# Conformer convolution as Toeplitz blocks on TensorE, with the layer norm's variance taken about a centre of six tiles

### What is the reference?

```python
a, g = split(h @ w_in + b_in, 2)          # (256, 1024) each
u = a * sigmoid(g)
c[t, d] = b_dw[d] + sum(w_dw[i, d] * u[t - 30 + i, d] for i in range(31))   # depthwise, causal
c = layer_norm(c) * ln_g + ln_b           # over the 1024 channels, eps 1e-5
y = silu(c) @ w_out
```

### Which lines change?

The depthwise convolution on TensorE becomes a product with banded (Toeplitz) blocks. A block of 64 channels is laid out as 128 rows, even tokens in 64 of them and odd tokens in the other 64 (ScalarE copies u so), and one matmul of 128 x 128 over 128 columns applies one delay of two tokens. Ten delays cover 19 taps (tiles 0 to 4), twelve cover 23 (tiles 5 to 7); VectorE does the other 12 or 8. The blocks are built on the host and loaded by DMA, 16 blocks of 128 x 1280 or 128 x 1536 floats, into a ring of four. GpSimd's taps and the ScalarE-made diagonals are gone, and the conv_in weights are split by VectorE alone. VectorE adds the result out of PSUM in four pieces per tile.

The layer norm takes its mean by matmuls with a matrix of 1/1024, which give it on all partitions. After six tiles, a centre (8/6 of their partial mean) is formed; GpSimd and VectorE subtract it, ScalarE squares, TensorE sums, and the variance is corrected by the square of mean minus centre. Besides, the small w2 weights load later, on ScalarE's queue, and two temporaries share other buffers.

```diff
-CONV_PE_LAST = 20
-CONV_PE, CONV_POOL = 12, 4
+CONV_DELAYS = [10] * 5 + [12] * 3
+CONV_RING = 4
+CONV_MOST = 6
-POOL_SHARE = ("w_in", "wkv_x", "conv_in")
+POOL_SHARE = ("w_in", "wkv_x")
...
+            def load_toeplitz(b):
+                if b == 0:
+                    kept(sp, "down0", 3)
+                if b >= CONV_RING:
+                    sp.wait_ge(S["conv_pe"], b - CONV_RING + 1)
+                s = b % CONV_RING
+                width = CONV_DELAYS[b // 2] * P
+                sp.dma_start(toep_ring[s][:, 0:width], dram["conv_toep"][b][:, 0:width]).then_inc(S[f"toep{s}_in"], 16)
...
             for n in range(RAW_SLOTS, len(ORDER)):
+                k = n - conv_unit - RAW_SLOTS - SPLIT_SLOTS
+                if k == 0:
+                    for b in range(CONV_RING):
+                        load_toeplitz(b)
+                if CONV_RING // 2 <= k < KT:
+                    load_toeplitz(2 * k)
+                    load_toeplitz(2 * k + 1)
                 load(n)
...
             def convolve(k):
-                for i in range(n_pe):
-                    pe.wait_ge(S["conv_diag"], TAPS_BEFORE[k] + i + 1)
-                    m = mm(bank[:, 0:T], ring[:, i * P:(i + 1) * P], u[:, k, i:i + T], i == 0, i == n_pe - 1)
-                m.then_inc(S["conv_pe"], 1)
+                for half in range(2):
+                    b = 2 * k + half
+                    toep, out = toep_ring[b % CONV_RING], bank[:, half * P:(half + 1) * P]
+                    pe.wait_ge(S[f"toep{b % CONV_RING}_in"], 16 * (b // CONV_RING + 1))
+                    for d in range(delays):
+                        m = mm(out, toep[:, d * P:(d + 1) * P], phases[:, b, d:d + P], d == 0, d == delays - 1)
+                    m.then_inc(S["conv_pe"], 1)
+
+            def conv_mean(k):
+                pe.wait_ge(S["conv_done"], k + 1)
+                out = banks[4][:, 0:T] if k < CONV_MOST else banks[4][:, T:2 * T]
+                m = mm(out, const("ones_d"), convt[:, k, :], k == 0, k in (CONV_MOST - 1, KT - 1))
...
             def conformer():
-                    if n >= 5 and n % 2 == 1:
-                        conv_sums((n - 5) // 2)
+                    if n >= 3:
+                        conv_mean(n - 3)
                     if n >= 2:
                         convolve(n - 2)
                 convolve(6)
-                conv_sums(2)
+                conv_mean(5)
                 convolve(7)
+                for p in range(CONV_MOST // 2):
                     pe.wait_ge(S["conv_squared"], p + 1)
+                    conv_variance(2 * p)
+                    conv_variance(2 * p + 1)
+                conv_mean(6)
+                pe.wait_ge(S["conv_squared"], CONV_MOST // 2 + 1)
+                conv_variance(6)
+                conv_mean(7)
+                pe.wait_ge(S["conv_squared"], CONV_MOST // 2 + 2)
+                conv_variance(7)
...
+            def conv_add(k):
+                last_step()
+                dve.wait_ge(S["conv_pe"], 2 * k + 2)
+                for half in range(2):
+                    rows = slice(half * HALF, (half + 1) * HALF)
+                    for phase in range(2):
+                        src = banks[5 + k % 3][phase * HALF:(phase + 1) * HALF, half * P:(half + 1) * P]
+                        dst = convt[rows, k, phase:T:2]
+                        m = dve.tensor_tensor(dst, src, dst, ALU.add)
+                m.then_inc(S["conv_done"], 1)
...
             def conv_norm():
+                dve.wait_ge(S["conv_done"], KT)
+                dve.wait_ge(S["conv_centre"], 1)
+                dve.tensor_tensor(tiles(squares)[:, last, :], convt[:, last, :], centre, ALU.subtract).then_inc(S["conv_last_centred"], 1)
                 dve.wait_ge(S["conv_mean"], 1)
+                step.add(dve.tensor_scalar(off, most, 1.0 - KT / CONV_MOST, None, ALU.mult))
+                step.add(dve.tensor_tensor(off, off, rest, ALU.add))
+                step.add(dve.tensor_tensor(mean, off, centre, ALU.add))
+                step.add(dve.tensor_tensor(off_sq, off, off, ALU.mult))
+                dve.wait_ge(S["conv_centred"], CONV_MOST // 2 + 1)
+                subtract(0)
+                subtract(1)
                 dve.wait_ge(S["conv_squares_summed"], 1)
+                dve.scalar_tensor_tensor(out=var, in0=banks[2][:, 0:T], scalar=LN_EPS, in1=off_sq, op0=ALU.add,
+                                         op1=ALU.subtract).then_inc(S["conv_var"], 1)
+                subtract(2)
+                subtract(3)
                 dve.wait_ge(S["conv_root"], 1)
+                step.add(dve.reciprocal(inverse, root))
...
                     conv_in(n)
+                    if n < 7:
+                        low(unit + n + 3)
                     if n >= 2:
                         conv_taps(n - 2)
-                    low(unit + n + 3)
+                        conv_add(n - 2)
...
                 conv_norm()
+                low(unit + 10)
...
+            def conv_centred():
+                centre = conv_th[:, 0:T]
+                pool.wait_ge(S["conv_centre"], 1)
+                for p in range(CONV_MOST // 2):
+                    pool.tensor_tensor(tiles(squares)[:, two(p), :], convt[:, two(p), :],
+                                       centre.unsqueeze(1).broadcast_to([P, 2, T]), ALU.subtract).then_inc(S["conv_centred"], 1)
+                pool.wait_ge(S["conv_done"], KT - 1)
+                pool.tensor_tensor(tiles(squares)[:, KT - 2, :], convt[:, KT - 2, :], centre, ALU.subtract).then_inc(S["conv_centred"], 1)
...
+            def conv_phases(k):
+                for half in range(2):
+                    rows = slice(half * HALF, (half + 1) * HALF)
+                    act.wait_ge(S["conv_u"], k + 1)
+                    for phase in range(2):
+                        m = act.activation(phases[phase * HALF:(phase + 1) * HALF, 2 * k + half, U_PAD // 2:],
+                                           u[rows, k, U_PAD + phase:U_PAD + T:2], ACT.Copy)
+                m.then_inc(S["conv_phases"], 1)
```

More of the change, by code:

```diff
@@ L34 @@
 CONV_TAPS = 31
-CONV_PE_LAST = 20
-CONV_PE, CONV_POOL = 12, 4
+CONV_DELAYS = [10] * 5 + [12] * 3
+CONV_WIDTH = max(CONV_DELAYS) * P
+CONV_PE = 2 * min(CONV_DELAYS) - 1
+CONV_BLOCKS = D // HALF
+CONV_RING = 4
+CONV_MOST = 6
 NSA_HEADS, NSA_GROUPS, NSA_DIM = 16, 4, 64
@@ L64 @@
     ("norm_final_g", KT), ("norm_mix_2", 2 * KT), ("norm_ffn_2", 2 * KT), ("conv_b_in", 2 * KT),
-    ("conv_w_dw", CONV_TAPS * KT), ("conv_b_dw", KT), ("ln_g", KT), ("ln_b", KT),
+    ("conv_w_dw", (CONV_TAPS - CONV_PE) * KT), ("conv_b_dw", KT), ("ln_g", KT), ("ln_b", KT),
     ("q_gain", 1), ("k_gain", 3), ("cmp_b1", 2), ("cmp_pos", 2 * CMP_BLOCK), ("b_i", 1), ("b_f", 1),
@@ L76 @@
 C32 = [("ident", P), ("ones", P), ("half_cols", 2), ("rotate", P), ("pick", ML_HEADS * P),
-       ("cmp_seen", NT * CMP_W), ("inv_freq", 1), ("head_rows", NSA_R)]
+       ("cmp_seen", NT * CMP_W), ("inv_freq", 1), ("head_rows", NSA_R), ("ones_d", P)]
 C16 = [("ident16", P), ("distance", 2 * P), ("slopes", ATT_HEADS * P), ("causal", P),
@@ L206 @@
 SIGNALS = """
-vecs_in consts_in positions_in mem_in x0_in x1_in x2_in x3_in slot0_in slot1_in slot2_in slot3_in w1_in stored
+vecs_in consts_in positions_in mem_in x0_in x1_in x2_in x3_in slot0_in slot1_in slot2_in slot3_in w1_in w2_in toep0_in toep1_in toep2_in toep3_in stored
 weights_hi weights_lo weights_lo_pool half_done lin_done lin_read_dve lin_read_act
@@ L218 @@
 twice_gain twice_squared twice_summed twice_inverse twice_root twice_diag twice_spread twice_rows
-conv_gate conv_u conv_diag conv_pe conv_pool conv_out_of conv_done conv_sums conv_mean_diag conv_mean
-conv_centred conv_squared conv_squares_summed conv_inverse conv_root conv_root_diag conv_root_spread
+conv_gate conv_u conv_phases conv_pe conv_done conv_most conv_mean conv_centre conv_last_centred conv_less_mean
+conv_centred conv_squared conv_squares_summed conv_var conv_root
 conv_scaled conv_silu conv_hi conv_lo
@@ L257, in build @@
         c16 = sb("c16", C16_N, BF16)
-        w2 = sb("w2", 2 * P)
         small = sb("small", SMALL)
@@ L321, in build @@
         gate_rows = sb("gate_rows", 7 * T, F32, mix_scope)
-        gm2 = sb("gm2", 2 * T, F32, mix_scope)
+        gm_end = sb("gm_end", T, F32, mix_scope)
         G = slice(0, ML_HEADS)
@@ L365, in build @@
         conv_act = Operand("conv_act", KT, conf_scope)
-        diag_ring = [sb(f"conv_diag{i}", CONV_PE_LAST * P, F32, conf_scope) for i in range(2)]
-        pool_tap = sb("conv_pool_tap", T, F32, conf_scope)[:, :]
-        pool_acc = [sb(f"conv_pool{i}", T, F32, conf_scope)[:, :] for i in range(2)]
+        phases = sb("conv_phases", CONV_BLOCKS * (T + U_PAD) // 2, F32, conf_scope)[:, :].rearrange("p (b t) -> p b t", b=CONV_BLOCKS)
+        toep_ring = [sb(f"conv_toep{i}", CONV_WIDTH, F32, conf_scope) for i in range(CONV_RING)]
         conf_scope.close()
-        def pe_taps(k):
-            return CONV_PE if k < KT - 2 else CONV_PE_LAST
```

(157 more changed lines are left out.)

### What does the profiler show before the change?

How to read it: one execution, slowest core, us unless ns; L and a number is a source line. 1 busy time by engine, 2 the same in 40 slices (tenths; PEclk the granted TensorE clock), 3 DMA queues, 4 the chain that set the end, 5 groups by cost and what they waited for, 6 DMA issues and landing times.

```text
span 1182.0 us, 21157 instructions
## 1 busy us (share of the span) xinstructions
PE 1126.5 (95%) x8998; PEld 1081.5 (92%) x8998; DVE 793.7 (67%) x1245; ACT 570.2 (48%) x994; POOL 155.8 (13%) x109
## 2 busy tenths in 40 slices
PE   5997999989999999997699999999999999999998
PEld 5887889889999999986699999999998879999998
DVE  4688456848988654999557666564757765766653
ACT  5555345535544446446355544444326665544432
POOL 3323211000000003775210000011000001000000
PEclk9998999999999999998799999999989999999999
DMA  9332344504654564221135554566322003555352
GB/s 360 128 138 89 126 143 167 190 36 171 216 184 148 170 218 181 106 72 72 36 108 188 205 181 145 188 231 226 143 103 103 9 1 108 214 182 200 127 195 84
DMA packets 27311, 174.10 MB, mean 147 GB/s; under 512 B 3024, under 2 KB 3536, under 8 KB 11088
## 3 DMA queue, kind: packets, MB, share of 16 engines
q1 hardware_dynamic: 26928, 168.55, 39.9%
q10 hardware_dynamic: 288, 4.19, 0.9%
HBM read 171.68 MB, written 1.05 MB: 146 GB/s over the span
## 4 chain that ended last, share of the span: by engine, by line
PE 78%; DVE 16%; ACT 3%; issue 1%; DMA 1%; SPq 0%; POOL 0%; ACTq 0%; DVEq 0%; POOLq 0%
PE bank L480 77%; DVE conv L1434 5%; DVE low_ring L1087 3%; DMA raw_ring<-in_w_in 1%; ACT high_ring L1894 1%; DVE mqk L1181 1%; PE bank L899 1%; DVE nsa_small L1604 1%; DVE nsa_w L1630 0%; DVE u L1454 0%; ACT nsa_w L2169 0%; DVE kc L1228 0%; DVE norm_diag L1112 0%; ACT h_hi L1915 0%; DVE conv L1437 0%
## 5 line engine op out<-in xcount | busy, mean ns | idle before, releaser
L1894 ACT ACTIVATE high_ring<-raw_ring 128x1024 fp32r<-128x1024 f32 (+2 forms) x346 | 318.7, 969 | 380.4 <-PE bank L480 375.9
L480 PE MATMUL bank<-h_hi,high_ring 128*128 128x256 f32 (+1 forms) x1584 | 447.5, 282 | 17.2 <-DVE h_lo L1107 8.8
L480 PE MATMUL bank<-h_lo,high_ring 128*128 128x256 f32 (+1 forms) x1584 | 443.0, 280 | 0.0
L480 PE MATMUL bank<-h_hi,low_ring 128*128 128x256 f32 (+1 forms) x1584 | 442.8, 280 | 0.0
L1087 DVE TENSOR_TENSOR low_ring<-raw_ring,high_ring 128x1024 fp32r<-128x1024 f32 (+3 forms) x319 | 355.0, 1151 | 117.9 <-ACT high_ring L1894 117.7
L480 PEld LDWEIGHTS bank<-h_hi,high_ring 128*128 128x128 f32 (+1 forms) x1584 | 301.4, 190 | 19.5 <-issue 16.5
L480 PEld LDWEIGHTS bank<-h_lo,high_ring 128*128 128x128 f32 (+1 forms) x1584 | 301.7, 190 | 0.4 <-issue 0.2
L480 PEld LDWEIGHTS bank<-h_hi,low_ring 128*128 128x128 f32 (+1 forms) x1584 | 301.1, 190 | 0.2
L480 PE MATMUL bank<-hidden_hi,high_ring 128*128 128x256 f32 x528 | 145.7, 276 | 0.0
L480 PE MATMUL bank<-hidden_lo,high_ring 128*128 128x256 f32 x528 | 145.7, 276 | 0.0
L480 PE MATMUL bank<-hidden_hi,low_ring 128*128 128x256 f32 x528 | 145.7, 276 | 0.0
(11 more groups left out here) (297 smaller groups left out, 1631.7 us busy)
## 6 DMA issues: line engine op xcount, KB each, us to landing
raw_ring<-in_ffn_in SPq DMA_DIRECT2D x44, 1024.0 KB, 4.7
raw_ring<-in_w_up SPq DMA_DIRECT2D x22, 1024.0 KB, 4.8
raw_ring<-in_ffn_out SPq DMA_DIRECT2D x32, 704.0 KB, 4.1
raw_ring<-in_w_in SPq DMA_DIRECT2D x11, 1024.0 KB, 8.6
raw_ring<-in_w_down SPq DMA_DIRECT2D x16, 704.0 KB, 4.1
raw_ring<-in_nsa_in SPq DMA_DIRECT2D x10, 1024.0 KB, 6.4
raw_ring<-in_wkv_x SPq DMA_DIRECT2D x8, 1024.0 KB, 4.7
raw_ring<-in_conv_in SPq DMA_DIRECT2D x8, 1024.0 KB, 4.9
```

Of the source, the lines that this page charges most:

```text
L480: return pe.matmul(out, lhs, rhs, start=start, stop=stop, skip_group_check=True)
L1894: act.activation(hi[:, ks, :], raw[:, ks, :], ACT.Copy).then_inc(S["weights_hi"], 1)
```

### How long did it take before?

| | |
|---|---|
| median time | 1188.25 us |
| profiled execution, its own time / span | 1183.79 us / 1182.0 us |
| busy: TensorE, VectorE, ScalarE, GpSimd | 1126.5, 793.7, 570.2, 155.8 us |
| chain that ended last | TensorE 78%, VectorE 16%, ScalarE 3% |
| VectorE taps (line 1434) on that chain | 5% of the span |
| stretch 495 to 510 us: TensorE, VectorE busy | 15.00 and 14.43 of 15.00 us |
| stretch 540 to 555 us: TensorE, VectorE busy | 8.09 and 14.32 of 15.00 us |
| stretch 572 to 590 us: TensorE, VectorE busy | 11.13 and 6.77 of 18.00 us, granted clock 0.54 |
| DMA share, 540 to 555 us | 0.20 |

### What did the forecast say?

The prediction took VectorE to set the pace in the changed stretch; 15 us from the convolution and 5 from the norm made -20, with 2 kept back for mutual waits: 1170 us, range 1162 to 1180.

### Did it help?

| | before | after |
|---|---|---|
| median | 1188.41 us | 1198.7 us |
| lowest, highest of 8 runs | 1184.35, 1197.47 | 1197.57, 1200.76 |
| span of the profiled execution | 1182.0 us | 1196.5 us |

The account below looks back on a forecast made before the run.

Parts of the forecast that it names:

- sum over the changed stretch: Conformer convolution and layer norm, up to the output projection: -20 us in all, 2 kept back, giving 1170 us.
- Sum -15 - 5 = -20: Conformer: convolution ends 15 us earlier and the layer norm shortens by about 5 us, 20 us saved together.
- 2 kept back: Whole forecast: 2 us of the 20 us saving held back for mutual waits between engines.
- VectorE sets the pace: Conformer convolution before the change: VectorE's 96 taps of 635 ns fill 60.9 us and follow one another.
- mutual waiting: Convolution after the change: TensorE's round about 11.3 us, VectorE's near 11, so each waits a little for the other.
- GpSimd's work slowed VectorE's taps: Convolution: taps not slowed take about 0.50 us; with GpSimd out, 43 us in place of about 64, so -21.
- The 84 taps: VectorE in the convolution: taps fall from 104 to 84, at 0.51 us each 43 us.
- TensorE's convolution: Convolution on TensorE: 172 matmuls over 128 columns, 344 records at 0.13 us, 45 us in place of 53.4.
- The feared case: TensorE's convolution: 0.24 us a record makes 82 us, 37 more than assumed, about 1205 us; chance of slower 0.05.
- The last addition: End of the convolution on VectorE: near 557 us in place of 571.40, 15 us earlier.
- The norm: Layer norm, last addition to output projection: 12 us in place of 17.8, six tiles being prepared beforehand; about -5.

### Why was the prediction wrong?

It forecast 1170 us (1162 to 1180) from a sum over the changed stretch, and measured was 1198.7.

**The main cause: tensors moved, and TensorE's dense matmuls slowed nearly everywhere.** The change shortens a list of small vectors, lengthens a table of constants and takes another tensor out, all of them allocated ahead of the activations; the activations so moved down by 1120 bytes per partition against the weight rings. An fp32r matmul of 128 x 128 over 256 columns then took 0.120 us in place of 0.113, at a granted clock of 1.00 in both (335 against 356 in 40 us). TensorE is busy all through the feed-forward networks (40.00 of 40.00 us), so it all lies on the path: the second network took 192.3 us in place of 182.0. One stage that was not slowed is the Conformer's output projection, 25.0 us against 25.3. With 96 unused bytes put ahead of the activations, and not one instruction altered, the changed kernel took 1167.8 us, 0.981 of the kernel before; the kernel before with 32 such bytes took 1214.5 us, 1.0218 of itself. The shift therefore cost 1.0081 - 0.981 = 2.7%, about 32 us, against some 20 us that the change is worth.

The Trainium skill ("SBUF — State Buffer", section "Who interferes with whom") gives TensorE two independent read ports, one for the moving operand and one for weight loads, and says that TensorE never waits on anyone. By that a shift could change nothing; the runs here differ with it by 2 to 3% of the whole time, and the measurement decides.

**The step that failed** is the silent one in "Sum -15 - 5 = -20": that what the diff does not rewrite keeps its time. It did not: +16 us ahead of the Conformer and +24 us behind it. The diff showed the shift in the widths of three tables, and the prediction has no term for it.

**The sum over the changed stretch was right in kind, and too small.** With the 96 bytes in place, the time of 1167.8 us lies beside the forecast of 1170. That it lies so near is partly luck: in the execution that was traced the Conformer stretch gave 25.0 us (135.6 - 110.6) where 20 were forecast, less 2 kept back, and the part ahead of it still took 7.6 us more than in the kernel before (461.2 against 453.6), most of it in the first feed-forward network, which ran at 0.117 us a matmul.

- VectorE sets the pace: true of the kernel before, and only half true after. Between 470 and 570 us TensorE was busy 96.7 of 100 us, and between 483 and 557 us the chain of waits lies on TensorE for two long pieces, 27.7 us, and mostly on VectorE for the rest. That is the mutual waiting that the prediction expected of two nearly equal rounds. The two pieces (start, duration, what):

```profile
515.48 10.93 PE bank L494 x90
...
537.66 16.73 PE bank L494 x140
```

- GpSimd's work slowed VectorE's taps: borne out. The 84 taps were forecast at 43 us and took 39.0 + 3.9 = 42.9; the 76 that also add took 513 ns in the mean against 635 before. Where GpSimd still works, centring tiles from 560.7 to 565.5 us, two taps took 1.39 us each and one 0.84, where others take 0.50. Chain of waits of the kernel after (start, duration, what):

```profile
562.12 1.39 DVE conv L1461
...
563.53 1.39 DVE conv L1461
...
564.95 0.84 DVE conv L1461
...
565.81 0.50 DVE conv L1461
```

  The Trainium skill ("SBUF — State Buffer", section "Who interferes with whom") has it that a VectorE instruction with two SBUF inputs contends with a GpSimd instruction that reads SBUF; the trace agrees, with these numbers.
- TensorE's convolution, forecast at 45 us (0.13 a record): 39.6 us (0.115), with 0.5 us of waiting, for ScalarE's copies and not for the blocks' DMA. The feared case, 0.24 us a record and 1205 us in all, did not come about; that the time ended near it is chance.
- The last addition was to come 15 us earlier. Counted from the first conv_in matmul it came at 568.80 - 469.81 = 99.0 us, before at 571.40 - 453.62 = 117.8: 18.8 us earlier.
- The norm was put at 12 us and took 10.7, though the 256-wide reciprocal alone holds 1.67 us.

**What stays open.** That the distance from the moving operand to the tensors ahead of the unused bytes counts is shown: in the kernel before, 32 bytes ahead of all tensors cost nothing. What meets what is narrowed down by the end of the launch, where TensorE works on while no other engine and no DMA does. Kernel before (first row) and after; columns: stretch, length, busy time and instructions (x) of TensorE, its weight loads, VectorE, ScalarE and GpSimd, granted clock, DMA share, GB/s:

```profile
1172.00:1178.00 6.00, 6.00 (x56) 6.00 (x55) 0.00 (x0) 0.00 (x0) 0.00 (x0) 1.00 0.00 0
1184.00:1190.00 6.00, 6.00 (x52) 6.00 (x51) 0.00 (x0) 0.00 (x0) 0.00 (x0) 1.00 0.00 0
```

The changed kernel is as slow there as elsewhere, 52 matmuls where 56 fit before. So neither the writes of ScalarE and VectorE into the weight rings nor the DMA is needed for it. What is left in SBUF is TensorE's own reading, of the moving operand and of the weights; how the two hinder each other is not shown.

Nor is the rule of the distance known. Steps from start to start in the second network: activations shifted against the rings by 0 and -1024 bytes gave 0.113 us, -896 and +32 gave 0.118, -96 (of hidden, the networks' inner activation), -1088 and -1120 gave 0.120. And the distance alone does not fix the pace: with 96 bytes the first feed-forward network ran at 342 matmuls in 40 us and the other two at 355, in one execution; with h alone put back, the activation that feeds each network (1177.7 us in all), its matmuls ran at 355 in the first two networks and at 342 in the third. Something that differs from stage to stage has a part in it. Whether it is also behind the spread of runs of one kernel (1161.9 to 1168.7 us with 96 bytes) is not shown, since one execution of each kernel was traced.

### What carries over to other kernels?

Where TensorE is the bound, compare the pace of untouched matmuls (matmuls in a fixed stretch at equal granted clock) before judging a change by its total: an edit to the size of an earlier buffer can move the total by 2 to 3 per cent, as here. Pin the distance between the activations and the weight rings, by allocating the tables that may change size behind both (not tried here), and try a few sizes of unused space between them; here 96 bytes were worth about 31 us, more than the change itself. A gain in one stage is read between marks within the trace, not from the total.

### What was not expected of the hardware?

A matmul whose two operands merely lie at another distance in SBUF runs up to 6% slower (0.120 against 0.113 us), at an even pace and at full granted clock, with TensorE shown as busy throughout: nothing in busy shares or waits gives it away, only the count of instructions. Absolute alignment is not what counts: with all tensors moved by 32 bytes the kernel took 1188.1 us (0.9976), with the activations alone moved by 32 bytes 1214.5 us (1.0218). And it takes no second engine: the slow pace stays when TensorE alone is at work. An f32 matmul over 128 columns cost 0.115 us a record, hardly more than one over two columns (0.113).
